# Depthwise convolution of a decoder trunk: which engine does which taps, and in what order

### Which function is being tuned?

```python
D_MODEL, SEQ, CONV_WIDTH, CONV_KERNEL = 1024, 512, 2048, 31

def conformer_conv_branch(h, w_in, b_in, conv_w, conv_b, norm_g, norm_b, w_out, b_out):
    proj = h @ w_in + b_in
    val, glu_gate, z = jnp.split(proj, 3, axis=-1)
    u = val * jax.nn.sigmoid(glu_gate)
    u = lax.conv_general_dilated(
        u, conv_w[:, None, :], window_strides=(1,), padding=[(CONV_KERNEL - 1, 0)],
        dimension_numbers=('NWC', 'WIO', 'NWC'), feature_group_count=CONV_WIDTH) + conv_b
    u = jax.nn.silu(layer_norm(u, norm_g, norm_b))
    u = u * jax.nn.silu(z)
    return u @ w_out + b_out

def reference(x, ...):
    h = x
    for layer in range(2):
        if layer < 1:
            y = conformer_conv_branch(h, ...)
        else:
            k_nope, k_rope, v = shared_latent_kv(h, ...)
            y = mla_branch(h, k_nope, k_rope, v, ...)
        h = layer_norm(2 ** 0.5 * h + y, ln_g[layer], ln_b[layer])   # (2 * DEPTH) ** 0.25
    return h
```

### What was edited?

Three things change. First, in place of all taps of tile 3 and nine of tile 14, ScalarE and GpSimd do the first 3 to 8 taps of ten tiles (`PREFIX`), 52 taps in place of 40; VectorE takes over from there, tile 3 included. For each of those ten tiles ScalarE also does the first product of VectorE's second chain (`start_second`), in a buffer that it gets once VectorE has finished the tile two before. Second, up to three additions of each pair (and four products on ScalarE) stand ahead of the gating of the tile before, and one of the first tile's two matrix builds moves a pair earlier. Third, VectorE adds the parts of a TensorE tile in three operations instead of four, and tiles 10 and 11 are no longer done side by side.

```diff
--- before.py
+++ after.py
@@ -333,7 +333,7 @@
         stacked_landed = [sem(f"stacked_landed{g}") for g in range(PACKS)]
         pack_done, pack_kept = sem("pack_done"), sem("pack_kept")
         part_moved = [sem(f"part_moved{i}") for i in range(2)]
-        product_ready, product_added = sem("product_ready"), sem("product_added")
+        product_ready, product_added, second_ready = sem("product_ready"), sem("product_added"), sem("second_ready")
         tap_done, csum_done, pool_csum_done = sem("tap_done"), sem("csum_done"), sem("pool_csum_done")
         mean_done, centered, squared_even, squared_odd, vsum_done, vsum_odd_done, var_done = (
             sem("mean_done"), sem("centered"), sem("squared_even"), sem("squared_odd"), sem("vsum_done"), sem("vsum_odd_done"),
@@ -397,12 +397,12 @@
             entries = stack[:].rearrange("p (g e h) -> p g e h", e=ENTRIES, h=TAP_ROWS)
             return entries[PACK * j:PACK * (j + 1), :, (0 if j else 1):, :]
 
-        LATE_TILE, LATE_TAPS = 14, 9
-        SHARED_TILES = (3,)
-        VECTOR_TILES = tuple(t for t in range(CT) if t not in MATRIX_TILES and t not in SHARED_TILES)
-        shared_taps = [(t, k) for t in SHARED_TILES for k in range(TAPS)] + [(LATE_TILE, k) for k in range(LATE_TAPS)]
-        PAIR_SHARE = {5: 2, 6: 4, 7: 3, 8: 4, 9: 1, 10: 4, 11: 3, 12: 4, 13: 1, 14: 4, 15: 3}
-        Z_SHARE = {0: 1, 1: 2, 4: 2, 5: 2}
+        PREFIX = {3: 5, 4: 8, 6: 5, 7: 3, 8: 7, 10: 5, 11: 4, 12: 6, 14: 4, 15: 5}
+        VECTOR_TILES = tuple(t for t in range(CT) if t not in MATRIX_TILES)
+        shared_taps = [(t, k) for t, taps in PREFIX.items() for k in range(taps)]
+        PAIR_SHARE = {5: 5, 6: 5, 7: 3, 8: 5, 9: 3, 10: 5, 11: 2, 12: 5, 13: 3, 14: 5, 15: 2}
+        Z_SHARE = {0: 2, 1: 2, 4: 3, 5: 2}
+        BEFORE_GATING = 3
 
         def added_before(n):
 
@@ -470,44 +470,38 @@
             return 16 * (c // RAW_SLOTS + 1) + extra
 
         POOL_SUM_BEGINS = 6
-        POOL_SUM = SHARED_TILES + (0, 2, 4, 6) + MATRIX_TILES[:3] + (7, 8, 10, 11, 12)
-        HALF_TAPS = 16
-        SIDE_BY_SIDE = (10, 11)
-        PARTS_AFTER = {7: 0, 11: 1, 12: 2, LATE_TILE: 3}
+        POOL_SUM = (0, 2, 3, 4, 6, 7, 8, 10, 11) + MATRIX_TILES[:3] + (12,)
+        PARTS_AFTER = {6: 0, 10: 1, 14: 2, 15: 3}
         LOW_TAPS_AT = 40
-        VECTOR_ORDER = (0, 2, 4, 6, 7, 8, 10, 11, 12, 15, LATE_TILE)
-
-        def first_tap(t):
-
-            return LATE_TAPS if t == LATE_TILE else 0
+
+        def prefix_added(t):
+
+            return added_before(sum(taps for of, taps in PREFIX.items() if of <= t))
 
         def middle_tap(t):
 
-            return HALF_TAPS + first_tap(t) // 2
-
-        def vector_groups():
-
-            n = 0
-            while n < len(VECTOR_ORDER):
-                t = VECTOR_ORDER[n]
-                if t in SIDE_BY_SIDE:
-                    yield [(t, 0, TAPS) for t in SIDE_BY_SIDE]
-                    n += len(SIDE_BY_SIDE)
-                else:
-                    yield [(t, first_tap(t), middle_tap(t)), (t, middle_tap(t), TAPS)]
-                    n += 1
+            first = PREFIX.get(t, 0)
+            return first + (TAPS - first + 1) // 2
+
+        def chains(t):
+
+            first, middle = PREFIX.get(t, 0), middle_tap(t)
+            return (first, middle), (middle + 1 if t in PREFIX else middle, TAPS)
+
+        def second_start(t):
+
+            n = list(PREFIX).index(t)
+            return z_a[:, n % 2, :] if t < 14 else u[:, t - 7, PAD:]
 
         def whole_at():
 
             done, ends = 0, {}
-            for group in vector_groups():
-                tiles = [t for t, _, _ in group]
-                done += sum(end - first for _, first, end in group) + (tiles[0] == tiles[1])
-                for t in tiles:
-                    ends[t] = done
-                if tiles[1] in PARTS_AFTER:
-                    done += PARTS
-                    ends[MATRIX_TILES[PARTS_AFTER[tiles[1]]]] = done
+            for t in VECTOR_TILES:
+                done += sum(end - first for first, end in chains(t)) + 1
+                ends[t] = done
+                if t in PARTS_AFTER:
+                    done += PARTS - 1
+                    ends[MATRIX_TILES[PARTS_AFTER[t]]] = done
             return ends
 
         def pair_taps(t):
@@ -823,14 +817,16 @@
                         first_lo()
                     else:
                         split_lo(2 * t + w, w, (2 * t + w) % SLOTS)
+                for n in pair_taps(t)[:BEFORE_GATING]:
+                    add_product(n)
                 if t > 0:
                     glu(t - 1, (t - 1) % 2)
                 if t in BEGINS:
                     conv_input_lo(BEGINS.index(t))
-                if t - 2 in BEGINS:
-                    pack_matrices(BEGINS.index(t - 2), 0)
-                    pack_matrices(BEGINS.index(t - 2), 1)
-                for n in pair_taps(t):
+                for low in range(2):
+                    if t in ((4, 5)[low], BEGINS[1] + 2, BEGINS[2] + 2):
+                        pack_matrices((t - 4) // 4, low)
+                for n in pair_taps(t)[BEFORE_GATING:]:
                     add_product(n)
 
             def add_product(n):
@@ -878,10 +874,7 @@
 
                 for n in range(first, min(first + 2, len(POOL_SUM) - 1)):
                     for t in POOL_SUM[0 if n == 0 else n + 1:n + 2]:
-                        if t in ends:
-                            pool.wait_ge(tap_done, ends[t])
-                        else:
-                            pool.wait_ge(product_added, added_before(TAPS))
+                        pool.wait_ge(tap_done, ends[t])
                     wait(pool, pool_csum_done, n)
                     if n == 0:
                         pool.wait_ge(product_added, added_before(len(shared_taps)))
@@ -1026,11 +1019,13 @@
                     split_hi(2 * t + w, w, (2 * t + w) % SLOTS, 16 * (t + 1))
                 keep_pack_after(2 * t - 3)
                 keep_value(t - 1, (t - 1) % ROUND)
+                if t in BEGINS:
+                    conv_input_hi(BEGINS.index(t))
+                for n in pair_taps(t)[:BEFORE_GATING + 1]:
+                    tap_times_u(n)
                 keep_pack_after(2 * t - 2)
                 keep_gate_half(t - 1, (t - 1) % ROUND)
-                if t in BEGINS:
-                    conv_input_hi(BEGINS.index(t))
-                for n in pair_taps(t):
+                for n in pair_taps(t)[BEFORE_GATING + 1:]:
                     tap_times_u(n)
 
             def tap_times_u(n):
@@ -1041,10 +1036,20 @@
                     act.wait_ge(u_ready, t + 1)
                     nc.scalar.activation(acc[:, t, :], u[:, t, 0:SEQ], ACT.Identity, scale=tap,
                                          bias=vec[:, V_CONVB + t:V_CONVB + t + 1]).then_inc(product_ready, 1)
+                    start_second(t)
                 else:
                     wait(act, product_added, added_before(max(0, n - 3)))
                     nc.scalar.activation(tap_product[n % 4][:], u[:, t, k:k + SEQ], ACT.Copy, scale=tap
                                          ).then_inc(product_ready, 1)
+
+            def start_second(t):
+
+                before = [of for of in PREFIX if of < t]
+                if len(before) > 1:
+                    act.wait_ge(tap_done, whole_at()[before[-2]])
+                k = middle_tap(t)
+                nc.scalar.activation(second_start(t), u[:, t, k:k + SEQ], ACT.Copy,
+                                     scale=conv_w[:, t * TAPS + k:t * TAPS + k + 1]).then_inc(second_ready, 1)
 
             def conv_input_hi(m):
                 act.wait_ge(u_ready, MATRIX_TILES[m] + 1)
@@ -1395,6 +1400,7 @@
             CONV_BANK, SUM_BANK = (4, 5), 7
 
             ADDED = [t for t in whole_at() if t not in POOL_SUM]
+            STARTED = list(PREFIX)
 
             def add_to_csum(part, n):
 
@@ -1409,24 +1415,25 @@
             def one_tap(t, k, first, inner, before):
 
                 column = t * TAPS + k
+                tap, moved = conv_w[:, column:column + 1], u[:, t, k:k + SEQ]
                 if k == 0:
                     dve.wait_ge(u_ready, t + 1)
-                    nc.vector.tensor_scalar(inner[:], u[:, t, 0:SEQ], conv_w[:, column:column + 1],
-                                            vec[:, V_CONVB + t:V_CONVB + t + 1], ALU.mult, ALU.add
+                    nc.vector.tensor_scalar(inner[:], moved, tap, vec[:, V_CONVB + t:V_CONVB + t + 1], ALU.mult, ALU.add
                                             ).then_inc(tap_done, 1)
-                elif k == first and first == first_tap(t):
-                    dve.wait_ge(product_added, added_before(len(shared_taps)))
-                    nc.vector.scalar_tensor_tensor(out=inner[:], in0=u[:, t, k:k + SEQ], scalar=conv_w[:, column:column + 1],
-                                                   in1=acc[:, t, :], op0=ALU.mult, op1=ALU.add).then_inc(tap_done, 1)
+                elif k == first and t in PREFIX:
```

(57 more changed lines are left out.)

### Where does the old version spend its time?

How to read it: one execution, slowest core, us unless ns; L and a number is a source line. 1 busy time by engine, 2 the same in 40 slices (tenths; PEclk the granted TensorE clock), 3 DMA queues, 4 the chain that set the end, 5 groups by cost and what they waited for, 6 DMA issues and landing times.

```text
span 807.5 us, 11221 instructions
## 1 busy us (share of the span) xinstructions
PE 793.3 (98%) x3835; PEld 671.2 (83%) x3835; DVE 590.0 (73%) x1003; ACT 374.3 (46%) x660; POOL 521.3 (65%) x318
## 2 busy tenths in 40 slices
PE   7999999999999999999999999999999999999996
PEld 6888888888888888888998788888898889888885
DVE  2499999999999869993723290048789888876217
ACT  4433544535353478621432444156767666655110
POOL 4567989989797773684455357337777676377430
PEclk9999999999999999999999999999999999999999
DMA  5445555655574414643233326226666755663412
GB/s 198 130 132 134 159 164 153 185 149 157 157 185 117 144 53 139 201 130 105 79 113 109 105 78 170 65 56 194 189 199 193 213 181 152 188 188 128 157 52 105
DMA packets 132367, 115.14 MB, mean 143 GB/s; under 512 B 17530, under 2 KB 109792, under 8 KB 132316
## 3 DMA queue, kind: packets, MB, share of 16 engines
q1 hardware_dynamic: 132316, 114.49, 48.3%
HBM read 91.01 MB, written 14.80 MB: 131 GB/s over the span
## 4 chain that ended last, share of the span: by engine, by line
PE 95%; DMA 2%; DVE 1%; ACT 0%; issue 0%; SPq 0%; DVEq 0%
PE bank L1806 88%; DMA x_in<-in_x_dram 1%; PE bank L1894 1%; PE bank L2117 1%; PE bank L1891 1%; PE bank L2118 1%; PE bank L1892 1%; DMA prob_moved<-prob_kept 1%; DMA prob_kept<-prob 0%; PE bank L1991 0%; PE bank L2110 0%; DVE prob L1703 0%; PE bank L1824 0%; PE bank L2044 0%; PE bank L2108 0%
## 5 line engine op out<-in xcount | busy, mean ns | idle before, releaser
L805 POOL TENSOR_TENSOR w_lo<-w_raw,w_hi 128x1024 fp32r<-128x1024 f32 x102 | 253.6, 2496 | 123.5 <-ACT w_hi L998 116.4
L1426 DVE SCALAR_TENSOR_TENSOR bank<-u,conv_w,bank 128x512 f32<-128x512 f32 x301 | 199.9, 748 | 0.0
L998 ACT ACTIVATE w_hi<-w_raw 128x1024 fp32r<-128x1024 f32 x102 | 107.3, 1057 | 114.3 <-DMA w_raw<-in_a_w_in_dram 50.6
L1806 PE MATMUL bank<-xt_hi,w_lo 128*128 128x512 f32 (+1 forms) x392 | 152.5, 389 | 0.0
L1806 PE MATMUL bank<-xt_lo,w_hi 128*128 128x512 f32 (+1 forms) x392 | 151.1, 385 | 0.0
L1806 PE MATMUL bank<-xt_hi,w_hi 128*128 128x512 f32 (+1 forms) x392 | 151.0, 385 | 0.0
L1806 PEld LDWEIGHTS bank<-xt_lo,w_hi 128*128 128x128 f32 x392 | 73.9, 189 | 15.2 <-issue 0.5
L1806 PEld LDWEIGHTS bank<-xt_hi,w_lo 128*128 128x128 f32 x392 | 73.9, 189 | 15.0 <-issue 0.5
L1806 PEld LDWEIGHTS bank<-xt_hi,w_hi 128*128 128x128 f32 x392 | 73.9, 188 | 14.9
L1806 PE MATMUL bank<-ht_hi,w_lo 128*128 128x512 f32 (+1 forms) x208 | 76.4, 367 | 0.0
L1806 PE MATMUL bank<-ht_lo,w_hi 128*128 128x512 f32 (+1 forms) x208 | 75.8, 365 | 0.0
(11 more groups left out here) (220 smaller groups left out, 1725.6 us busy)
## 6 DMA issues: line engine op xcount, KB each, us to landing
w_raw<-in_a_w_in_dram SPq DMA_DIRECT2D x48, 512.0 KB, 3.9
w_raw<-in_b_w_in_dram SPq DMA_DIRECT2D x20, 512.0 KB, 3.6
prob_kept<-prob SPq DMA_DIRECT2D x16, 640.0 KB, 3.3
prob_moved<-prob_kept SPq DMA_DIRECT2D x64, 160.0 KB, 3.2
stacked<-u_kept SPq DMA_DIRECT2D x64, 132.0 KB, 4.1
w_raw<-in_a_w_out_dram SPq DMA_DIRECT2D x16, 512.0 KB, 4.0
w_raw<-in_b_w_out_dram SPq DMA_DIRECT2D x16, 512.0 KB, 3.6
bundle_raw<-in_b_w_uq_dram SPq DMA_DIRECT2D x16, 256.0 KB, 4.2
```

Of the source, the lines that this page charges most:

```text
L805: nc.gpsimd.tensor_tensor(w_lo[slot][:], w_raw[raw][:], w_hi[slot][:].bitcast(F32), ALU.subtract).then_inc(w_lo_ready, 1)
L998: nc.scalar.activation(w_hi[slot][:], w_raw[raw][:], ACT.Copy).then_inc(w_hi_ready, 1)
L1426: nc.vector.scalar_tensor_tensor(out=inner[:] if k < TAPS - 1 else acc[:, t, :], in0=u[:, t, k:k + SEQ], scalar=conv_w[:, column:column + ...
L1806: last = nc.tensor.matmul(out_ap, a, b, start=(start and n == 0 and m == 0), stop=(stop and n == len(parts) - 1 and m == 2))
```

### How long did it take before?

| | before |
|---|---|
| median of 3 runs | 806.0 us |
| profiled execution, its own time | 809.28 us |
| its span, granted clock | 807.5 us, 0.996 |
| TensorE matmuls busy | 793.3 us (98%) |
| TensorE weight loads busy | 671.2 us (83%) |
| VectorE busy | 590.0 us (73%) |
| ScalarE busy | 374.3 us (46%) |
| GpSimd busy | 521.3 us (65%) |
| additions of tap products on GpSimd | 38, mean 1298 ns |
| chain that ended last | PE 95%, DMA 2%, DVE 1% |

### What happened to the run time?

New time over old: 1.0167, so slower.

The changed kernel takes 819.82 us (median of 4 runs, 819.17 to 820.06) against 806.24 us before (4 runs): a ratio of 1.0167, 95% interval 1.015 to 1.0185, 13.6 us slower. Its profiled execution has a span of 818.1 us at a mean granted clock of 0.992 (before 807.5 us and 0.996).

The account below looks back on a forecast made before the run. The prediction took TensorE to bound this stretch, its program unchanged. With 0 us gained from VectorE's saved work and 0.3 us lost to a late weight split, it forecast 806.3 us, range 805.0 to 808.3.

Parts of the forecast that it names:

- VectorE finishes 10 to 15 us earlier: Channel sum ahead of the mean: with 334 VectorE operations for 357, at 0.66 us each, whole some 10 to 15 us earlier.
- The gain becomes idle time of VectorE, 0 us at the end: At the channel sum: its reading matmul stays at 277.1 us behind that chunk's matmuls, so VectorE's saving gains 0 us.
- A late weight split costs 0 to 2 us, in pair 14: Pair 14: ScalarE's wait for tile 10 puts the split at about 193 us, before 190.7; cost 0.3 us, 0 to 2.
- The price of a standstill: TensorE in pair 14: split at about 193 us against arrival at 191.3 plus a 1.4 us pack, priced 0.3 us.
- The strongest other side: VectorE some us later at tile 10, ScalarE holds the gate, weights late in pairs 10 to 14: about 809 us; slower 0.13.

### Why was the prediction wrong?

The main cause of the 13.6 us: the ten hand-overs from ScalarE and GpSimd to VectorE made 20 of VectorE's operations read both inputs from SBUF, and these took 34.1 us instead of 15.0, because GpSimd was at its own work: the four with no GpSimd instruction beside them took 0.75 or 0.76 us, and each of the other 16 ended 0.55 to 0.57 us after a GpSimd instruction had ended. The 19.1 us more are more than the 15.2 us that the change saves (23 operations of 0.66 us). VectorE was late, and TensorE, which has the longest work, stood for it. With only the second SBUF input taken away (the partial sums not added) the kernel took 810.42 us against 805.66 us before in the same job. With ScalarE's waits for VectorE taken away as well it took 806.17 us against 807.14 us, a ratio of 0.9993 (0.9977 to 1.0008). With only the waits taken away it took 821.34 us against 807.14 us, and TensorE stood 11.6 us for the channel sum. So VectorE's lateness is the main cause. ScalarE's wait chose the place where TensorE paid, and cost something of its own only once the lateness was gone: it is what differs between the runs of 810.42 and 806.17 us.

- **"VectorE finishes 10 to 15 us earlier": wrong, the step that failed.** It took 0.66 us for every operation, a pace read from operations with one input in SBUF and one in PSUM. The operations that take over have a new kind of input pair and were not priced apart. Beside GpSimd's weight splits they took up to 2.9 us, with GpSimd idle 0.75 us. So VectorE had the channel sum whole 7.6 us later than before, and ended tile 10, which the prediction counted out to about 184 us, at 194.0 us on the clock of the kernel before. The Trainium skill, "SBUF — State Buffer", section "Who interferes with whom", says that a VectorE instruction with two SBUF inputs contends with a GpSimd instruction that reads SBUF, and that whichever is first holds the shared ports for its whole instruction while the other waits. An estimate from that rule is that such an operation takes up to one GpSimd operation longer, here a split of 2.4 us; the trace agrees, with at most 2.9 - 0.75 = 2.1 us more.
- **"The gain becomes idle time of VectorE, 0 us at the end": right, but only once the contention is gone.** With neither the second SBUF input nor the waits the sum was whole 6.8 us earlier, the matmul that reads it stood at 277.10 us as before, and the time was the same (the ratio of 0.9993). The 6.8 us are fewer than the forecast 10 to 15 here too: VectorE waited 5.3 us for GpSimd's partial sums and 1.3 us for its share of the channel sum, terms that the prediction put at nothing.
- **"A late weight split costs 0 to 2 us, in pair 14": right in mechanism, wrong in place and size.** The chain (VectorE ends a tile, ScalarE starts the second chain, products, gate, gating, additions, split) ran as described, but first in pair 10, where tile 8's start waited 8.29 us for tile 6 and TensorE stood 4.33 us; in pair 14 it waited 5.27 us and TensorE stood 3.00 us. The prediction follows the count of operations through such a wait for tile 10 alone. Without the second SBUF input the forecast of this one place nearly held: VectorE ended tile 10 at 185.4 us, ScalarE stood 5.35 us for it, TensorE 1.8 us, and the reader of the channel sum came 2.1 us late where 0.3 us, from 0 to 2, were forecast. (The prediction has GpSimd's additions spread alike but for pairs 5, 9 and 13; pair 11 differs too, with two in place of three. They cost nothing, as said below.)
- **The price of a standstill was too low.** It was put down as the idle time alone. After the 4.33 us the granted clock was 0.51, the 1.2 GHz level, and the next 6 us held 15 matmuls where 28 fit at the full clock. After the 3.00 us the first matmuls still ran at full pace, and then seven started 0.43 us apart instead of 0.23, with two more in between. That is about 3 and 1.6 us more. Idle and slow together, 4.3 + 3 + 3.0 + 1.6 = 12 us, are most of the 13.2 us by which the reader of the channel sum was late.
- **The strongest other side, "VectorE late, ScalarE holds the gate for it, 809 us": that is what happened, at 819.8 us.** It was priced at 3 us since nothing in the sum made VectorE late by more than a few us, and a range up to 808.3 us followed from that.
- **What wasn't the cause.** The additions ahead of the gating: with all of them behind it again the kernel took 826.24 us, so with these prefixes the order saves 6 to 7 us. The 42 additions on GpSimd in place of 38: they were all there in the run of 806.17 us. The parts added in three operations were not tried apart. The first of each three reads two SBUF inputs too: four of them took 5.3 us together, about 2.3 us above 0.75 us each, beside the 19.1 us of the 20 operations. In the run of 806.17 us they were there as well, at 6.0 us, so they alone cost no time.

What is left open: the loss doesn't divide into a part of the slow operations and a part of ScalarE's wait that add up. With the slow operations alone the loss is 14.2 us (821.34 against 807.14), with the wait alone 4.8 us (810.42 against 805.66), and both together 13.6 us. And in the profiled executions 1.5 us of the changed kernel's loss, and 2.0 us of that of the run of 810.42 us, arise behind the matmul that reads the channel sum, where no experiment looked.

### What carries over to other kernels?

When work moves between engines, price the operation at the seam apart: look where each of its inputs lies and what GpSimd does meanwhile, and take its duration from a row with the same places of inputs, not from its neighbours. Before an engine with little spare time is made to wait in order for another, follow the count of both through every such wait, not only the one that looks tightest, and see what stands behind it in the waiting engine's queue. And an engine that is already ahead of a fixed reader gains nothing from less work; it can only lose.

### What did the runs show of the hardware that wasn't expected?

- The same VectorE instruction (512 elements, two SBUF inputs, output in PSUM) took between 0.75 and 2.90 us, by what GpSimd did. Where a GpSimd instruction ran beside it, it ended 0.55 to 0.57 us after the end of one, 16 times of 16 in the changed kernel and 18 of 18 in the kernel with ScalarE's waits taken away. With one SBUF input the 20 took 0.75 us each (mean) in the same places. A split of GpSimd that began while such an operation was in progress took 2.84 us, the one ahead of it 2.40.
- Four standstills of TensorE, of 3.00 to 12.11 us, were each followed by matmuls at half the full clock, whatever it had waited for: after 4.33 us for about 6 us (15 matmuls), after 12.11 us for about 4 us (9 matmuls, 0.43 us apart). After 11.6 us at the channel sum the granted clock had fallen within the idle time already (0.70 and then 0.50), and only the two matmuls that read the sum and the three behind them were slow. After the 3.00 us the first matmuls ran at full pace and the clock fell only then. After a standstill of 1.84 us, in the kernel without the second SBUF input, it stayed at 1.00.
